# Norms of a two-layer hybrid decode step: square sums in four column strips, root and reciprocal on 130 columns, and the scales spread back by small products

**Trace summary.** One profiled execution on the slowest core, in us unless ns is written; L12 is line 12 of the kernel. 1 busy time (PEld: TensorE's weight loads), 2 busy tenths in 40 slices (PEclk: granted clock), 3 DMA queues, 4 the chain that ended last, 5 costly groups with the idle time before them and its releaser, 6 DMA issues.

```text
span 1975.0 us, 32960 instructions
## 1 busy us (share of the span) xinstructions
PE 1837.9 (93%) x13225; PEld 1649.7 (84%) x13225; DVE 1021.1 (52%) x1376; ACT 830.2 (42%) x1211; POOL 112.8 (6%) x165
## 2 busy tenths in 40 slices
PE   6999999898999999998999998958999999999993
PEld 4888999897998999997889998947878878878872
DVE  4366554735322322335665537445576576586584
ACT  3336525323221122224365353235466465475472
POOL 1000010000101010000000100010000000000002
PEclk8999999999999999998999999988999999999995
DMA  9822234225766663224222342129577587587574
GB/s 378 337 101 86 98 137 189 86 86 190 236 231 221 237 232 122 76 85 150 68 86 87 132 183 88 53 88 364 188 296 281 184 319 272 181 326 266 184 287 140
DMA packets 96887, 362.91 MB, mean 184 GB/s; under 512 B 12196, under 2 KB 12228, under 8 KB 94976
## 3 DMA queue, kind: packets, MB, share of 16 engines
q1 hardware_dynamic: 65968, 241.07, 34.1%
q0 software_dynamic: 30800, 120.14, 17.0%
HBM read 310.80 MB, written 50.36 MB: 183 GB/s over the span
## 4 chain that ended last, share of the span: by engine, by line
PE 82%; DVE 5%; DMA 5%; ACT 4%; issue 1%; SPq 1%; POOL 0%; POOLq 0%; DVEq 0%; ACTq 0%
PE ps L626 47%; PE ps L740 16%; PE ps L758 9%; PE ps L780 2%; DMA xs<-slots 2%; PE ps L662 1%; DMA slots<-Yo_large 1%; DMA first_ada<-weights 1%; DVE mf L1882 1%; SPq L446 1%; PE ps L720 1%; PE ps L893 1%; PE ps L905 1%; PE ps L1015 1%; PE ps L700 1%
## 5 line engine op out<-in xcount | busy, mean ns | idle before, releaser
L626 PE MATMUL ps<-Hh,wh 128*128 128x260 f32 x2080 | 607.3, 292 | 22.7 <-DVE Hl L1806 17.2
L626 PE MATMUL ps<-Hl,wh 128*128 128x260 f32 x2080 | 593.7, 285 | 0.0
L626 PE MATMUL ps<-Hh,wl 128*128 128x260 f32 x2080 | 592.9, 285 | 0.0
L626 PEld LDWEIGHTS ps<-Hh,wh 128*128 128x128 f32 x2080 | 398.1, 191 | 42.6 <-issue 41.4
L626 PEld LDWEIGHTS ps<-Hl,wh 128*128 128x128 f32 x2080 | 397.9, 191 | 0.6
L626 PEld LDWEIGHTS ps<-Hh,wl 128*128 128x128 f32 x2080 | 398.0, 191 | 0.0
L1566 DVE TENSOR_TENSOR wl<-raw,wh 128x1024 fp32r<-128x1024 f32 x168 | 205.5, 1223 | 335.1 <-ACT wh L1200 334.6
L1200 ACT ACTIVATE wh<-raw 128x1024 fp32r<-128x1024 f32 x168 | 177.0, 1054 | 231.4 <-PE ps L626 228.7
L740 PE MATMUL ps<-further,XE 128*128 128x512 f32 (+1 forms) x840 | 189.8, 379 | 0.0
L740 PE MATMUL ps<-wh,XE 128*128 128x512 f32 (+1 forms) x592 | 182.7, 381 | 6.2 <-DVE XE L1680 6.2
L740 PEld LDWEIGHTS ps<-further,XE 128*128 128x128 f32 x840 | 147.2, 189 | 29.3
(11 more groups left out here) (370 smaller groups left out, 2679.3 us busy)
## 6 DMA issues: line engine op xcount, KB each, us to landing
raw<-weights SPq DMA_DIRECT2D x243, 512.0 KB, 3.4
more<-weights SPq DMA_DIRECT2D x192, 512.0 KB, 5.4
ada<-weights POOLq DMA_DIRECT2D x16, 1536.0 KB, 7.6
slots<-nothing POOLq DMA_DIRECT2D x28, 704.0 KB, 11.8
first_ada<-weights POOLq DMA_DIRECT2D x8, 2048.0 KB, 12.5
gates<-stage POOLq DMA_DIRECT2D x32, 260.0 KB, 2.8
first_ada<-weights SPq DMA_DIRECT2D x16, 512.0 KB, 16.1
g<-gates POOLq DMA_DIRECT2D x2, 3120.0 KB, 11.8
```

What stands on the lines that cost most here:

```text
L626: mm = pe.matmul(out, w, v[:, cols], start=first and q == 0, stop=last and q == 2)
```

**Old kernel.**

| what | value |
|---|---|
| median of 3 runs | 1976.36 us (1974.95 to 1978.6) |
| the profiled execution, its own time | 1976.56 us |
| its span | 1975.0 us |
| mean granted TensorE clock over the span | 0.963 of full speed |
| TensorE busy (PE) | 1837.9 us, 93% |
| weight loads (PEld) | 1649.7 us, 84% |
| VectorE busy (DVE) | 1021.1 us, 52% |
| ScalarE busy (ACT) | 830.2 us, 42% |
| chain that ended last | PE 82%, DVE 5%, DMA 5%, ACT 4% |
| granted clock, 353 to 356 us (branch products start) | 0.50 |
| granted clock, 458 to 475 us (feed-forward of layer 0) | 1.00 |

**Computes.**

```python
def _rms(x, g):
    x32 = x.astype(jnp.float32)
    y = x32 * lax.rsqrt(jnp.mean(x32 * x32, axis=-1, keepdims=True) + EPS)
    return (y * g.astype(jnp.float32)).astype(x.dtype)

def _mixer(...):
    z = h @ w_in
    ...
    g_out = _rms(g_out, gn_g).reshape(b, s, GV_W).astype(h.dtype) * jax.nn.silu(rb)
    merged = jax.nn.sigmoid(gate_a) * (a_out @ wpa) + jax.nn.sigmoid(gate_b) * (g_out @ wpb)
    return merged @ w_out, (new_k, new_v, S.astype(state_dtype))

def _layer(x, c, ada_w, ada_b, n1, n2, mix_params, ffn_params, is_moe, cache):
    mod = (jax.nn.silu(c) @ ada_w + ada_b)[:, None, :]
    sh1, sc1, g1, sh2, sc2, g2 = jnp.split(mod, 6, axis=-1)
    h = _rms(x, n1) * (1 + sc1) + sh1
    mix, new_state = _mixer(h, *mix_params, cache)
    x = x + g1 * mix
    h = _rms(x, n2) * (1 + sc2) + sh2
    ...
    x = x + g2 * f.reshape(b, s, d)
    return x, new_state
```

**Change tried.** The square sums of the three later norms go into four column strips of one bank: strip j holds the sums of columns 130j to 130j+129 on 32 partitions, so that root and reciprocal run over 130 columns and not 520. Four products with a column of the identity matrix as weights (broadcast over 128 outputs) bring the reciprocal back to all partitions, into PSUM, and VectorE reads it from there. The new tokens' tile is multiplied by its gain first and by the scale after. The group norm sums its four heads into four row strips of two banks, takes one root and one reciprocal for all, and spreads two heads before the branch products and two after the first branch slab. The branch's first eight tiles use two pairs of banks and not three. A root of a spare cell is taken ahead of the norm, during the output projection and the last feed-forward slabs. Five modulation slabs (EARLY = 5) run in the first norm gap of layer 0, two before the spread and three behind it, and the others move up by five places; their loads start once the merged tiles are made rather than after the residual. QN is 130, STRIP is 32, STRIPS is 4. The order of the PSUM pairs is set back to its start ahead of the router and feed-forward stages. Hunks that only rename semaphores or declare cells are left out.

```diff
@@ -331,8 +334,11 @@
             for name in ("br", "wo", "ht", "ff"):
+                if name in ("ht", "ff"):
+                    turn[0] = PAIRS - 1
                 for k in range(njobs[name, l]):
-                    place_job(name, l, k)
+                    place_job(name, l, k, 2 if name == "br" and k < BR else PAIRS)
+            turn[0] = PAIRS - 1
@@ -397,6 +403,10 @@
             return 2 * l + which
+
+        def scale_bank(l, which):
+
+            return 2 if l == 1 and which == 1 else 4
@@ -552,7 +562,7 @@
-                    pool.wait_ge(sem("B_read"), 1)
+                    pool.wait_ge(sem("M_made"), KT)
                     for j in range(2):
@@ -656,6 +666,21 @@
+            def strip_sums(rhs, first, last):
+
+                for j in range(STRIPS):
+                    mm = pe.matmul(ps[STRIP * j:STRIP * j + STRIP, 7, 0:QN], ones[:, 0:STRIP], rhs[:, j * QN:j * QN + QN],
+                                   start=first, stop=last)
+                return mm
+
+            def scales_spread(l, which, bank):
+
+                pe.wait_ge(sem("ri_made"), nth_norm(l, which))
+                for j in range(STRIPS):
+                    mm = pe.matmul(ps[:, bank + j // 2, j % 2 * QN:j % 2 * QN + QN],
+                                   ident[:, STRIP * j:STRIP * j + 1].broadcast_to([P, P]), ri[:, 0:QN], start=True, stop=True)
+                mm.then_inc(sem("ri_spread"), 1)
+
             def plain(out_pair, lhsT, rhs, first, last):
@@ -836,6 +861,8 @@
+                if l:
+                    scales_spread(l, 0, scale_bank(l, 0))
                 first_two(base["w1", l], jobs["w1", l], Hh, Hl, "H_made", upto("H_made", l, 0))
@@ -1041,13 +1068,25 @@
-                def head_sum(h):
-                    if h == 0:
-                        pe.wait_ge(sem("o_read"), upto("o_read", l, 1))
-                    pe.wait_ge(sem("osq_made"), upto("osq_made", l, h + 1))
-                    if h > 1:
-                        pe.wait_ge(sem("gn_root"), upto("gn_root", l, h - 1))
-                    plain(2 + h % 2, ones, mf[:, h, :], True, True).then_inc(sem(f"gn{h}_done"), 1)
+                def head_sums():
+                    pe.wait_ge(sem("o_read"), upto("o_read", l, 1))
+                    pe.wait_ge(sem("osq_made"), upto("osq_made", l, GH))
+                    for half in range(2):
+                        for h in range(GH):
+                            mm = pe.matmul(ps[STRIP * h:STRIP * h + STRIP, 4 + half, 0:HN], ones[:, 0:STRIP],
+                                           mf[:, h, half * HN:half * HN + HN], start=True, stop=True)
+                    mm.then_inc(sem("gn_done"), 1)
+
+                def heads_spread(h0):
+                    if h0:
+                        pe.wait_ge(sem("og_made"), upto("og_made", l, h0))
+                    else:
+                        pe.wait_ge(sem("gn_ri"), upto("gn_ri", l, 1))
+                    for h in range(h0, h0 + 2):
+                        for half in range(2):
+                            mm = pe.matmul(ps[:, 4 + 2 * (h - h0) + half, 0:HN], ones[STRIP * h:STRIP * h + 1, :],
+                                           mf[STRIP * h:STRIP * h + 1, 4, half * HN:half * HN + HN], start=True, stop=True)
+                        mm.then_inc(sem(f"gb{h}_done"), 1)
@@ -1094,12 +1133,12 @@
                         state_read()
-                    if 32 <= k < 34:
-                        head_sum(2 * (k - 32))
-                        head_sum(2 * (k - 32) + 1)
+                    if k == 32:
+                        head_sums()
+                    if k == 34:
+                        heads_spread(0)
                 s0, j0 = base["br", l], jobs["br", l]
-                pe.wait_ge(sem("gn_root"), upto("gn_root", l, GH))
                 pe.wait_ge(sem("da_read"), upto("da_read", l, 1))
@@ -1110,11 +1149,13 @@
                                      before if m == 0 and k == 0 else None, acc_full[p]) for k in range(4)])
+                        if br == 0 and mp == 0:
+                            heads_spread(2)
...
                     pe.wait_ge(sem("sq_made"), upto("sq_made", l, KT + k + 1))
-                    return plain(3, ones, sq[:, k, :], k == 0, k == KT - 1)
+                    return strip_sums(sq[:, k, :], k == 0, k == KT - 1)
@@ -1127,6 +1168,7 @@
                     pe.matmul(ps[:, 2 * p, P:2 * P], ones, ones, start=False, stop=True).then_inc(acc_full[p], 1)
+                    scales_spread(l, 1, scale_bank(l, 1))
                     pe.wait_ge(sem("hfs_made"), upto("hfs_made", l, 2))
@@ -1147,19 +1189,24 @@
                     pe.wait_ge(sem("sq_made"), upto("sq_made", 1, k + 1))
-                    mm = plain(3, ones, sq_next[:, k % 2, :], k == 0, k == KT - 1)
+                    mm = strip_sums(sq_next[:, k % 2, :], k == 0, k == KT - 1)
                     mm.then_inc(sem("sq_read") if k + 1 < KT else sem("norm_summed"), 1)
+                for k in range(2):
+                    next_modulation(k)
+                scales_spread(l, 1, scale_bank(l, 1))
+                for k in range(2, EARLY):
+                    next_modulation(k)
                 first_two(s0, j0, Hh, Hl, "H_made", upto("H_made", l, KT))
-                next_modulation(0)
-                next_modulation(1)
+                next_modulation(EARLY)
+                next_modulation(EARLY + 1)
                 for e in range(ne):
...
                                  before if b == 0 else None, acc_full[p]) for b in range(KT)])
-                        next_modulation(e * EXP_SLABS + k)
+                        next_modulation(EARLY + e * EXP_SLABS + k)
                     pe.wait_ge(sem("hid_made"), upto("hid_made", l, (e + 1) * FE))
@@ -1316,7 +1363,7 @@
                         act.wait_ge(sem("norm_summed"), nth_norm(l, which))
-                        act.activation(two(rt[:]), pair(3), ACT.Sqrt, bias=eps[:], scale=1.0 / D).then_inc(sem("rt_made"), 1)
+                        act.activation(rt[:, 0:QN], ps[:, 7, 0:QN], ACT.Sqrt, bias=eps[:], scale=1.0 / D).then_inc(sem("rt_made"), 1)
                     if l == 1 and which == 1:
@@ -1483,22 +1530,22 @@
                             act.activation(mf[:, h, :], z[:, Z_Q + h, :], ACT.Square).then_inc(sem("osq_made"), 1)
-                    if 32 <= k < 34:
-                        for h in range(2 * (k - 32), 2 * (k - 32) + 2):
-                            act.wait_ge(sem(f"gn{h}_done"), upto(f"gn{h}_done", l, 1))
-                            act.activation(two(mf[:, 4 + h, :]), pair(2 + h % 2), ACT.Sqrt, bias=eps[:], scale=1.0 / GV
-                                           ).then_inc(sem("gn_root"), 1)
+                    if k == 32:
+                        act.wait_ge(sem("gn_done"), upto("gn_done", l, 1))
+                        act.activation(two(mf[:, 4, :]), pair(2), ACT.Sqrt, bias=eps[:], scale=1.0 / GV).then_inc(sem("gn_root"), 1)
                     if k == 32:
...
                     if 33 <= k < 35:
-                        group_high(k - 33)
                         gates_opened(k - 33)
...
                     if k < 2:
-                        group_high(k + 2)
+                        group_high(k)
+                    if k == 2:
+                        group_high(2)
+                        group_high(3)
                     if k < 4:
@@ -1514,6 +1561,8 @@
                         split_high(base["wo", l], k)
+                    if k == 1:
+                        act.activation(spare[:], eps[:], ACT.Sqrt)
                     if k:
@@ -1533,17 +1582,19 @@
                         split_high(s0, 2 * m, e * FE)
-                        next_modulation(e * EXP_SLABS + 2 * m)
+                        next_modulation(EARLY + e * EXP_SLABS + 2 * m)
                         p = take(j0, e * 30 + 2 * m)
...
                         split_high(s0, 2 * m + 1, e * FE)
-                        next_modulation(e * EXP_SLABS + 2 * m + 1)
+                        next_modulation(EARLY + e * EXP_SLABS + 2 * m + 1)
                         p, u = psj(j0, e * 30 + 2 * m + 1)
...
                         split_high(s0, 2 * FE + k, e * FE)
-                        next_modulation(e * EXP_SLABS + 2 * FE + k)
+                        if e and k == 0:
+                            act.activation(spare[:], eps[:], ACT.Sqrt)
+                        next_modulation(EARLY + e * EXP_SLABS + 2 * FE + k)
                         for m in range(KT):
@@ -1763,16 +1814,23 @@
+                    if l or which:
+                        bank = scale_bank(l, which)
+                        ri_all, ri_s = pair(bank // 2), ps[:, bank + 1, HN - NS:HN]
+                    else:
+                        ri_all, ri_s = two(ri[:]), ri[:, T:N]
+
                     def scaled(k):
-                        dve.scalar_tensor_tensor(out=tn[:, k, 0:T], in0=x[:, k, 0:T], scalar=mod[:, l, gain + k, 0:1], in1=ri[:, 0:T],
```

(49 more changed lines are left out.)

**Outcome.** Change in run time: -0.98%.

The changed kernel takes 1955.5 us (median of 4 runs, 1953.58 to 1961.07) against 1975.89 us for the kernel before (median of 4 runs, 1974.95 to 1978.6): ratio 0.9902, 95% interval 0.9884 to 0.992. The ratio is worked out over single runs, so it is not exactly the quotient of the two medians. Its profiled execution took 1953.58 us with a span of 1951.7 us.

The account below looks back on a forecast made before the run. TensorE, busy 93% of the span, was taken as the bound. Gaps 8.5, fill 2.5, sums 12, group norm waits 12.6 and clock 3 make 38.6 us, less 4: 1942 us, range 1930 to 1957, faster with 0.95.

Parts of the forecast that it names:

- 4 us taken off for the spreads and all new waits: Deduction from the 38.6 us sum, for spreading back, two pairs left for the first branch and modulation slabs loading together.
- modulation slabs loaded beside other slabs: Risk of new waits while modulation slabs load as other slabs arrive; covered within the 4 us taken off.
- Square sums: Strip sums of 130 columns take about 0.3 us against 0.88 full-width; 21 outside the gaps save about 12 us of TensorE.
- Norm gaps: Three gaps: table load away 0.7, root and reciprocal 2.8 won, small products 0.8 lost; about 2.8 us each, 8.5 in all.
- The table load: In each norm gap the 1.28 us load moves away; as the last square sum then shows, about 0.7 us is won.
- Group norm: Four reciprocals become one; both 6.3 us waits go: 12.6 us, plus 3 for the clock; head sums save 5, spreads cost up to 7.
- The clock part: In the group norm: about 3 us more because TensorE does not restart at half clock.
- The fill of the first gap: Five modulation slabs fill the first norm gap; two take 1.0 us, so 2.5 us leave the stages behind it.
- The other side: Strip passes cost 0.22 us each without overlap, adding 21 us, and the group norm's wait stays: about 1985 us; no separate chance given.

**Why the prediction was right in direction and range, and too large in size.**

The forecast was 1942 us, 1930 to 1957: faster by some 34 us, where 20.4 us came. The cause of the measured outcome is two gains and one loss. The group norm done for all heads at once gave 13.1 us (with it alone put back: 1968.61 us against 1955.5). The norms with their strips and early slabs, set against the kernel before with the old group norm, gave 8.3 us net (1968.61 us against the 1976.88 that the kernel before took in the runs beside it), and in that net is a loss of 12.1 us that one badly placed request for weights caused: with the third group of modulation slabs asked for as soon as its buffer was free, and nothing else changed, the kernel took 1943.42 us. Taken as additive, the norm part without that loss is worth about 20 us (8.3 + 12.1 = 20.4). No run put the strips back alone, so its parts are read from the traces: 6.6 us in the gaps, 5.1 for the sums and 6.1 for the slabs in the first gap, 17.8 us together.

The range held narrowly: 1955.5 us lies 1.5 us below its upper end, and one of the four runs, at 1961.07 us, lies above it. That the kernel with the load asked for in time took 1943.42 us, next to the forecast of 1942, is partly luck: the forecast had 7 us too much for the sums and 2 too much for the gaps, and 3.6 too little for the slabs in the first gap.

- **The step that failed: 4 us taken off for the spreads and all new waits.** The forecast named modulation slabs loaded beside other slabs as a risk and priced it as a shared transfer. What happened was an order of requests: GpSimd waited for the last split tile and cleared a tile before it asked for the third group, at 455.21 us, and TensorE stood still for 9.3 us until it landed. From within that wait on the granted clock was 0.66 of full speed (mean from 460 to 475 us). Both together cost 12.1 us by the medians and 12.2 us by the feed-forward stretch (438.46 against 426.24 us). The diff showed it: five slabs earlier in the gap make slab 6 the second slab behind the first two products, and slab 6 begins a group that the unchanged line asks for only after the norm.

- **Square sums: 12 us forecast for 21 sums outside the gaps, 5 us found.** The forecast set 0.88 us for a full sum against 0.3 us in strips, from passes of 0.06 us in a run of 16 with 256 columns, scaled down to 130. A sum in strips, and the distance from one sum to the next (start us, us, what), in the changed kernel, first one row of two sums back to back:

```profile
436.58 0.65 PE L672 MATMUL ps<-sq,cs 128*32 128x130 f32 x16
...
873.27 0.43 PE L672 MATMUL ps<-sq_next,cs 128*32 128x130 f32 x8
...
881.75 0.43 PE L672 MATMUL ps<-sq_next,cs 128*32 128x130 f32 x8
```

  and in the kernel before:

```profile
877.18 1.04 PE L662 MATMUL ps<-sq_next,cs 128*128 128x260 f32 x4
...
885.98 1.04 PE L662 MATMUL ps<-sq_next,cs 128*128 128x260 f32 x4
```

  From start to start 8.48 us instead of 8.80, so a strip sum saves 0.32 us and not 0.58. Counted by how far a sum pushes the products around it apart, a full one took the 0.88 us forecast and a strip one 0.55. The rate was not at fault: eight strip passes more in a row add 0.22 us (0.65 against 0.43). The other 0.33 us lies at the two ends of the run of strips, between full-width products, and the forecast had nothing for it. And only 16 of the sums lie between products (five in each output projection, six in the feed-forward stage); the others wait for a square anyway. 16 x 0.32 = 5.1 us. The Trainium skill, in TensorEngine Tiling (Array Packing), section Theoretical Speedup, puts the gain of strips of 32 outputs at up to four times. In this trace the strip sums stay well below it (0.55 against 0.88 us, 1.6 times).

- **Norm gaps: 8.5 us forecast for three, 6.6 found.** The forecast read its 17.2 us of waits as those of the three gaps; two of the gaps, at 7.4 us each, are in it and the third, at 6.0 us, is another line, which does no harm to a sum that goes by 2.8 us a gap. The first and the third lost 2.5 us each, close to the 2.8 forecast: the reciprocal went from 3.40 to 0.97 us, the root from 0.69 to 0.37, the spread took 1.16 us. The second lost only 1.55, since the spread itself ran slowly there:

```profile
884.63 0.97 DVE L1829 RECIPROCAL ri<-rt 128x130 f32<-128x130 f32 x1 [1.62 <-ACT rt L1366]
...
885.65 2.10 PE L680 MATMUL ps<-ri,cs 128*128 128x130 f32 x8 [1.49 <-DVE ri L1829]
```

  2.10 us at a granted clock of 0.64 (mean of 884 to 888 us), against 1.16 us at 1.00 (440 to 445 us) in the first gap. That modulation products fill the first gap and not the second is not the reason: with no modulation slabs in it the first gap took 6.71 us too, and its spread

```profile
445.86 1.16 PE L680 MATMUL ps<-ri,cs 128*128 128x130 f32 x8 [1.49 <-DVE ri L1829]
```

  Why the clock had fallen by the spread of the second gap, with 2.10 us in all four traces of the changed kernel and its variants, stays open. The table load went off the path as forecast. The Trainium skill gives about 1283 ns for one (ScalarE: Activation LUTs, What ACT_TABLE_LOAD costs), and the trace of the kernel before agrees with 1.28 us; the further drain of about 1380 ns that the page adds does not show there, as the root began 0.01 us after the load ended.

- **Group norm: 13.6 us forecast (12.6 for the waits, 3 for the clock, 5 for the head sums, less 7 for the spreads), 14.9 us by the two traces and 13.1 by the run with it put back.** The forecast's sum has only the first two; the 2 us by which the spreads were to outweigh the head sums can only be part of the 4 us taken off. The mechanism was as forecast: with four reciprocals of 3.4 us made one, VectorE frees the first pair in time, and the wait of 6.3 us in each layer became 1.8 us in layer 0 and 0.2 in layer 1. The clock part is not certain: with the load moved, and without the early slabs, the clock fell behind the 1.8 us in layer 0 all the same, and the stage gained 3.6 us there and not 6.7. What is left in layer 0 is another chain, the return of the stored gates, as the chain of waits there says:

```profile
324.83 12.52 DMA g<-gates
...
337.92 0.62 ACT g L1440
...
341.03 0.96 ACT wh L1247
...
344.56 0.76 DVE z L1942
```

- **The fill of the first gap: 2.5 us forecast for the five slabs' time alone.** With the load on time it is worth 6.1 us of the feed-forward stretch (432.31 us without the five slabs, 426.24 with them). The first products behind the gap also run at a higher clock: 11.66 us for the first two slabs instead of 13.75, 2.1 us. And a slab that stands alone between full-width products pushes them 0.76 us apart, 3.8 us for five, where the forecast took half of the 1.0 us of two back to back.

- **The other side, passes of strips one after the other at full price (1985 us), did not come**: a strip sum cost 0.55 us of TensorE's time against 0.88 for a full one.

**What to carry to other kernels.**

When work is moved forward into a gap, follow each of its inputs back to the line that asks for it: the producer's order (here a wait and a clearing ahead of the third request) was written for the old place of the work, and one request made 12.7 us earlier was worth 12.1 us. Price a wait of a TensorE-bound kernel with what the clock loses behind it: 9.3 us of waiting cost 12.1. Passes priced by the rate of a long run leave out what the run costs at its ends: a strip sum between full-width products took 0.55 us, and its eight passes are 0.22 of it. And a saving counts only for the repetitions that lie between products.

**What the runs showed of the hardware that was not expected.**

The same short wait can cost the clock or not. In layer 0 TensorE waits 1.8 us before the third branch tile in the changed kernel and with the third group of modulation slabs asked for earlier, which does not touch that stage; the granted clock between 340 and 352 us is 1.00 in the first,

```profile
340.00:352.00 12.00, 10.23 (x85) 9.64 (x84) 9.13 (x13) 6.31 (x10) 0.00 (x0) 1.00 0.44 154
```

and 0.86 in the second:

```profile
340.00:352.00 12.00, 10.20 (x71) 9.06 (x68) 7.15 (x9) 7.45 (x12) 0.00 (x0) 0.86 0.57 216
```

(a mean; from 350 to 354 us it was 0.50, which is 1.2 GHz). The stretch from the state reads to the output projection takes 69.10 us in the one and 72.19 us in the other, 3.1 us for the clock alone, all of it behind the wait; with no modulation slabs in the first gap it is 72.15 us, with a wait of 1.7 us. A gain of a few us in one trace next to such a wait is therefore within what the clock may give or take. The Trainium skill (TensorE: Matmul & The Clock Gate, What's actually happening) says that the clock is gated by how busy the array has lately been, on a window that runs freely. That waits of one length cost the clock in one run and not in another, as here, would fit that; no run here tests it.
